# Differential attention heads: the two maps of one key chunk are combined by GpSimd, those of the other by VectorE

### Which function is being tuned?

```python
def differential_attention(q, k, v, lam):
    ...
    def block(args):
        qb, i = args
        sc = jnp.einsum('bqhd,bkhd->bhqk', qb, k) * scale
        ...
        sc = jnp.where(causal, sc, -jnp.inf)
        p = jax.nn.softmax(sc, axis=-1).reshape(b, DIFF_HEADS, 2, Q_BLOCK, s)
        a = p[:, :, 0] - lam * p[:, :, 1]
        return jnp.einsum('bhqk,bkhd->bqhd', a, v)
```

### Which lines change?

The combination for key chunk c = 1 (the four heads' tile t = 1 has it) is made by GpSimd, in two operations: the second map times the ratio, in place, then the first plus the second. VectorE keeps the eight combinations of chunk c = 0. The ratio's last operation now counts up a semaphore of its own, `weighed`, which both engines wait for, and TensorE waits for `pooled` or `combined`, by chunk.

```diff
--- before.py
+++ after.py
@@ -858,7 +858,7 @@
     lambdas, lam_prod, junk = M["lambdas"], M["lam_prod"], M["junk"]
     z, turn_bank, o_bank = C["wide"], C["turn"], C["out_bank"]
 
-    names = ["scored", "gated", "scanned", "differed", "ends_set", "maxed", "bounded", "exped", "weighed", "combined",
+    names = ["scored", "gated", "scanned", "differed", "ends_set", "maxed", "bounded", "exped", "weighed", "combined", "pooled",
              "turned", "evacuated", "applied", "o_copied", "squared", "normed", "mixed", "laid", "mix_hi", "mix_lo",
              "lam_loaded", "lam_ready", "g_loaded", "dve_step", "pool_step"]
     S = {n: sem(n) for n in names}
@@ -963,7 +963,10 @@
                 pe.wait_ge(S["differed"], u["u"] + 1)
                 source = attn[u["u"] % ATTN_RING]
             else:
-                pe.wait_ge(S["combined"], u["u"] - FIRST_DIFF + 1)
+                if u["c"]:
+                    pe.wait_ge(S["pooled"], u["use"] // 2 + 1)
+                else:
+                    pe.wait_ge(S["combined"], u["use"] + 1)
                 source = probs[set_of(u["use"])][:, u["c"], :]
             for half in range(2):
                 if u["u"] == 0:
@@ -1140,12 +1143,13 @@
             else:
                 chain(dve.tensor_copy(total[held], sums[:, 0:4:2]))
             chain(dve.reciprocal(inverse[held], total[held]))
-            chain(dve.scalar_tensor_tensor(out=ratio[held], in0=total[held][:, 0:1], scalar=neg_lam, in1=inverse[held][:, 1:2],
-                                           op0=ALU.mult, op1=ALU.mult))
+            dve.scalar_tensor_tensor(out=ratio[held], in0=total[held][:, 0:1], scalar=neg_lam, in1=inverse[held][:, 1:2],
+                                     op0=ALU.mult, op1=ALU.mult).then_inc(S["weighed"], 1)
 
         def combine(u):
             held = set_of(u["use"])
             first, second = probs[held][:, u["c"], :], probs[held][:, 2 + u["c"], :]
+            dve.wait_ge(S["weighed"], u["use"] + 1)
             dve.scalar_tensor_tensor(out=first, in0=second, scalar=ratio[held], in1=first, op0=ALU.mult, op1=ALU.add)\
                .then_inc(S["combined"], 1)
 
@@ -1187,7 +1191,7 @@
                     (scan if entry["stick"] else maximum)(entry)
                 elif what == "weigh":
                     weigh(entry)
-                elif what == "combine":
+                elif what == "combine" and entry["c"] == 0:
                     combine(entry)
                 elif what == "norm":
                     norm(entry)
@@ -1221,10 +1225,19 @@
             chain(pool.tensor_scalar(var[n % 4][:, used], sum_sq[n % 4][:, used], 1.0 / width, EPS, ALU.mult, ALU.add))
             pool.tensor_tensor(var[n % 4][:, used], var[n % 4][:, used], C["exponent"][:, used], ALU.pow).then_inc(S["normed"], 1)
 
+        def combine(u):
+            held = set_of(u["use"])
+            first, second = probs[held][:, u["c"], :], probs[held][:, 2 + u["c"], :]
+            pool.wait_ge(S["weighed"], u["use"] + 1)
+            chain(pool.tensor_scalar(second, second, ratio[held], None, ALU.mult))
+            pool.tensor_tensor(first, first, second, ALU.add).then_inc(S["pooled"], 1)
+
         for time in range(LAST_TIME + 1):
             for what, entry in events(time):
                 if what == "score" and entry["stick"]:
                     differ(entry)
+                elif what == "combine" and entry["c"]:
+                    combine(entry)
                 elif what == "finish":
                     rstd(entry)
```

### Where does the old version spend its time?

One profiled execution on the slowest core, in us unless ns is written; L12 is line 12 of the kernel. 1 busy time (PEld: TensorE's weight loads), 2 busy tenths in 40 slices (PEclk: granted clock), 3 DMA queues, 4 the chain that ended last, 5 costly groups with the idle time before them and its releaser, 6 DMA issues.

```text
span 829.8 us, 10944 instructions; the slowest of 8 cores (816.7 to 829.8 us)
## 1 busy us (share of the span) xinstructions
PE 764.0 (92%) x4278; PEld 663.5 (80%) x4278; DVE 420.2 (51%) x517; ACT 319.4 (38%) x547; POOL 148.3 (18%) x134
## 2 busy tenths in 40 slices
PE   4777899999999799999997999988987999999995
PEld 3766678888887588888886999877867999999995
DVE  5888962344656200200008788788645554544543
ACT  4564611111111111311124666777554343534441
POOL 4336730012132000000004655201010000000000
PEclk9878999999999999999999999999998999999998
DMA  5884479755656821117993678676361646565521
GB/s 161 236 224 147 126 95 139 196 90 107 112 145 155 206 100 51 51 51 170 242 276 92 145 184 191 128 189 219 110 219 53 201 160 202 174 196 185 184 71 51
DMA packets 63555, 125.22 MB, mean 151 GB/s; under 512 B 6256, under 2 KB 31600, under 8 KB 61456
## 3 DMA queue, kind: packets, MB, share of 16 engines
q1 hardware_dynamic: 61648, 124.01, 56.8%
q10 hardware_dynamic: 1760, 0.36, 0.2%
q0 software_dynamic: 96, 0.14, 0.1%
HBM read 94.71 MB, written 28.61 MB: 149 GB/s over the span
## 4 chain that ended last, share of the span: by engine, by line
PE 58%; DVE 10%; DMA 6%; issue 5%; POOL 3%; ACT 3%; SPq 2%; DVEq 0%; POOLq 0%; ACTq 0%
PE turn L705 9%; PE wide L1358 8%; PE out L705 8%; PE turn L1523 8%; PE wide L672 8%; PE out L1523 8%; PE out L991 3%; PE wide L944 3%; DMA p_swapped<-p_raw 2%; DMA p_wraw<-in_w_qk 2%; DVE a_product L1110 2%; SPq L252 2%; PE turn L976 2%; POOL a_attn L1212 2%; DVE wide L1120 1%
## 5 line engine op out<-in xcount | busy, mean ns | idle before, releaser
L672 PE MATMUL wide<-p_hhi,p_whi 128*128 128x512 f32 x256 | 103.8, 405 | 2.4 <-DVE p_wlo L523 2.4
L672 PE MATMUL wide<-p_hlo,p_whi 128*128 128x512 f32 x256 | 101.8, 398 | 0.0
L672 PE MATMUL wide<-p_hhi,p_wlo 128*128 128x512 f32 x256 | 101.5, 397 | 0.0
L1388 DVE TENSOR_TENSOR f_wlo<-f_wraw,f_whi 128x1024 fp32r<-128x1024 f32 x66 | 77.3, 1220 | 11.1 <-ACT f_whi L1384 11.1
L1212 POOL TENSOR_TENSOR a_attn<-a_product 128x1024 f32<-128x1024 f32 x24 | 45.5, 1894 | 199.2 <-DVE a_product L1110 199.2
L991 PEld LDWEIGHTS out<-a_v,a_attnt 128*128 128x128 f32 x576 | 69.6, 192 | 6.8 <-issue 4.0
L434 ACT ACTIVATE p_out<-p_raw 128x512 fp32r<-128x512 f32 (+1 forms) x40 | 23.3, 585 | 126.8 <-DVE p_raw L576 89.8
L991 PE MATMUL out<-a_v,a_attnt 128*128 128x64 f32 (+1 forms) x576 | 69.1, 273 | 2.5 <-ACT a_attnt L1040 1.4
L944 PE MATMUL wide<-a_k,a_q 128*128 128x512 f32 x192 | 57.4, 426 | 10.2 <-ACT a_probs L1032 6.0
L1384 ACT ACTIVATE f_whi<-f_wraw 128x1024 fp32r<-128x1024 f32 x66 | 66.7, 1050 | 0.0
L672 PEld LDWEIGHTS wide<-p_hhi,p_whi 128*128 128x128 f32 x256 | 49.5, 193 | 14.0 <-DVE p_wlo L523 2.6
(11 more groups left out here) (159 smaller groups left out, 1679.4 us busy)
## 6 DMA issues: line engine op xcount, KB each, us to landing
k_scratch<-p_out SPq DMA_DIRECT2D x32, 512.0 KB, 5.6
a_k<-k_scratch SPq DMA_DIRECT2D x16, 1024.0 KB, 12.3
f_wraw<-in_w_gate SPq DMA_DIRECT2D x22, 512.0 KB, 3.3
f_wraw<-in_w_up SPq DMA_DIRECT2D x22, 512.0 KB, 5.3
f_wraw<-in_w_down SPq DMA_DIRECT2D x22, 512.0 KB, 5.2
p_wraw<-in_w_qk SPq DMA_DIRECT2D x16, 512.0 KB, 7.1
p_xraw<-in_x_all SPq DMA_DIRECT2D x16, 512.0 KB, 5.9
v_scratch<-p_vout SPq DMA_DIRECT2D x32, 256.0 KB, 2.2
```

The lines of the kernel that those rows point to most:

```text
L672: mm = pe.matmul(bank[o % 4][:, 0:w], w_part[s][:, c, :], h_part[:, c, :], start=(c == 0 and i == 0), stop=(c == KC - 1 and i == 2))
L1388: dve.tensor_tensor(w_lo[q % RING][:], w_raw[q % RING][:], w_hi[q % RING][:].bitcast(F32), ALU.subtract).then_inc(S["w_lo"], 1)
```

### How long did it take before?

| | |
|---|---|
| median of 2 runs | 827.05 us (825.84 to 828.26) |
| profiled execution | 831.64 us |
| its span (slowest core, core 2) | 829.8 us; the cores 816.7 to 829.8 us |
| mean granted TensorE clock | 0.966 to 0.973 over the cores |
| busy share of the span | PE 92%, PEld 80%, DVE 51%, ACT 38%, POOL 18% |
| chain that ended last, by engine | PE 58%, DVE 10%, DMA 6%, issue 5%, POOL 3%, ACT 3% |
| 540 to 560 us: busy of 20 us | PE 17.18, DVE 17.28, ACT 14.79, POOL 0.74; granted clock 1.00 |
| combining (DVE, line 1149) | 12 operations, 537.2 to 591.7 us, median 1284 ns |

### Faster or slower?

Run time stayed within half a per cent, up by 0.49%.

| | before | after |
|---|---|---|
| median of the runs | 830.88 us (30 runs) | 833.40 us (31 runs) |
| ratio, with its 95% interval | | 1.0049 [1.0027, 1.0071] |
| on the 827.05 us of before | 827.05 us | 831.1 us (829.3 to 832.9) |
| profiled execution, its span | 831.64 us, 829.8 us | 832.29 us, 830.5 us |
| GpSimd busy | 148.3 us | 168.4 us |

The change makes the kernel about 4 us slower. The stage grew by 5.2 us, of which 5.05 are waits of TensorE; the interval of the whole kernel, 2.2 to 5.9 us, holds that.

A forecast was written before the change was run, and what follows sets the result against it. In the differential heads TensorE was taken as busy almost always, its 5.7 us of waits for exponentials bounding the gain. Three pairs gain about 0.5 us each, the last loses 0.2: 1.3 us faster; forecast 826.0 us, range 823.5 to 829.0.

The forecast's parts named there:

- sum of four small gains and losses: Differential heads: about 0.5 us gained in each of the first three pairs, about 0.2 lost in the last: 1.3 us faster.
- the length of GpSimd's two operations: Combination on GpSimd: sum 1.894 us, product 0.9 to 1.2, with handing over 2.9 to 3.3 us against VectorE's 1.28.
- where VectorE's relief counts: Differential heads: without the combination the chain of maxima and exponentials runs up to 1.28 us earlier, four times.
- The first pair: First differential head: TensorE's turn moves from 539.05 to about 540.5, in idle time before 542.32; gain about 0.5 us.
- The two middle pairs: Second and third differential pairs: a gain of about 0.5 us each.
- The last pair: Last differential pair: map ready at 586.47, turned at 588.93; 2.46 us of slack just takes it; loss about 0.2 us.
- The other side: GpSimd and VectorE slow each other in SBUF: pair over 4.5 us, four turns wait about 1 us each, 831 us; no separate chance.

### Why was the prediction wrong?

The prediction was 826.0 us, 1 us faster (its sum of four small gains and losses gave 1.3); the kernel became about 4 us slower (ratio 1.0049 [1.0027, 1.0071]). GpSimd gets four combinations, one pair of maps of each differential head; "first" to "last pair" count these.

**The main cause, outright.** GpSimd needs 5.27 us for the combined map (2.85 for the product, 2.34 for the sum), where VectorE needed 1.28. From the ratio to TensorE's turn of the map the kernel before leaves 1.9, 4.3, 4.3 and 3.8 us in the four pairs. GpSimd starts 0.1 us after the ratio, so this alone asks for waits of 3.5, 1.1, 1.1 and 1.6 us, 7.3 in all; measured were 3.35, 1.04, 0.98 and 2.01, 7.4 in all. In the first three pairs the length costs at a second place, which ends at the same moment. GpSimd's sum comes so late that it overlaps VectorE's minimum of two numbers and holds it up (2.02, 1.26 and 1.20 us in place of 0.16), so the exponential and the next scores are late. TensorE's waits in the differential stage grew from 7.65 to 12.7 us and the stage from 71.95 to 77.15 us.

**Length or collision: either is enough for most of the loss, and they don't add.** With the combination left out TensorE waited 5.9 us in the stage. With GpSimd's two operations made aside, where nobody waits for them, it waited 11.55 us (collision alone, 5.65 more). With GpSimd clearing a tile for as long and TensorE waiting for it, 10.85 us (length with hardly a collision, 4.95 more). With both, 12.7 us, 6.8 more and not 10.6. Taking away one of the two gives back little: with the minimum turned into a reduction, which GpSimd doesn't hold up, the stage stayed at 77.4 us. Taking away what they have in common gives back all: with GpSimd's part cut to one operation of 2.38 us, the stage took 69.9 us.

Point by point:

- **The step that failed: the length of GpSimd's two operations.** It was put at 2.9 to 3.3 us; it is 5.27. The product was estimated at 0.9 to 1.2 us from the clearing of a tile, which only writes; it took 2.85 us. The Trainium skill, page "GPSIMD Engine Reference", section "4.1 Engine selection", calls one-input operations on GpSimd roughly line-rate; for this product on 1024 fp32 columns the trace does not agree, as it took longer than the two-input sum beside it. The sum was taken at the 1.894 us of a subtraction in the stick-breaking heads and took 2.34. The profile before had nearer rows that were not used, a product and a sum of two tiles of 512 columns:

```profile
L350 POOL TENSOR_TENSOR p_squaresum<-p_squaresum,p_square 128x512 f32<-128x512 f32 x24 | 33.6, 1398 | 18.4 <-ACT p_square L411 16.1
L368 POOL TENSOR_TENSOR p_swapped<-p_swapped,p_sin 128x512 f32<-128x512 f32 x16 | 25.6, 1603 | 129.2 <-DMA p_swapped<-p_raw 129.2
```

  With the same operations on 256 columns (0.90 us the product, 0.86 the sum) they give, as an estimate, 3.0 us for a product of 1024 columns and 2.5 for a sum.
- **A second step that failed: where VectorE's relief counts.** "Without it that chain runs up to 1.28 us earlier", which the sum put at about 0.5 us in each of the first three pairs. With the combinations left out altogether the waits for exponentials fell only from 5.7 to 5.25 us. In the first pair VectorE's next maximum then waited 0.92 us for TensorE's scores, and TensorE's idle time before the next scores fell by 0.27 us, from 2.24 to 1.97. In the second and third the maximum waited 1.53 and 1.45 us for scores and TensorE's waits did not change (0.4 us each). The largest gain, 0.7 us, came in the last pair, where TensorE waited 0.64 us in place of 1.35 for ScalarE's copy of a turned map, and there the sum had a loss. That all waits together fell by 1.75 us (1.3 on core 2), near the 1.5 of the sum's three gains, was luck. In the changed kernel the waits for exponentials fell from 5.7 to 3.1 us, mostly because TensorE came late to them.
- **The first pair.** The turn was to move by 1.5 us, within TensorE's idle time. It came 5.4 us after the ratio where it had come 1.9 us after it, with 3.35 us of waiting.
- **The two middle pairs.** The sum gave them no cost of GpSimd. They waited 1.04 and 0.98 us; with 2.9 to 3.3 us they would have had room.
- **The last pair.** "2.46 us of slack just takes it." It was short by 2.01 us: the map came about 4.0 us later and not 1.7 to 2.0, and TensorE stood at the turn about 0.4 us sooner after the ratio than before.
- **The other side, as it was named.** The prediction's strongest way to a slower kernel had the right condition, two operations of over 4.5 us together, and gave 831 us; 827.05 times 1.0049 is 831.1. That the number fits is partly luck: the four waits of about 1 us were 3.35, 1.04, 0.98 and 2.01, and shorter waits elsewhere made up for part. Its reason was only half right. GpSimd's operations were not slowed by VectorE: on all cores the four products took 2849 to 2857 ns and the four sums 2337 to 2347, whatever VectorE did. They are that long by themselves, and it is VectorE, coming second, that was held up. That a VectorE operation on two single numbers could be held up, and stand in front of an exponential, was not in the sum at all.
- **A rival that it did not name: the new semaphore.** With all combinations back on VectorE behind the same semaphore the stage took 71.8 us, as before.

### What carries over to other kernels?

Before work goes to a slower engine, price each of its operations from a row of that engine with the same inputs, not from one that only writes, and compare the length from release to use with the time that the timeline shows at each place: here 1.9, 4.3, 4.3 and 3.8 us, which one operation of 2.38 us met but for 0.46 us in the first pair (stage 69.9 us) and two of 5.27 us did not (77.15 us). Work taken from an engine gives time back only where that engine does not then wait for something else: look at what its next operation waits for. Then look at what else runs in that stretch: here even VectorE's operations on one or two numbers, with two SBUF inputs or as a copy, were held until GpSimd's sum was over (2.02 and 1.97 us), and what matters is who waits behind them. Where two delays end at the same moment, removing one shows nothing; run each of them alone.

### What did the runs show of the hardware?

- GpSimd multiplied 128 x 1024 fp32 values by a number per partition in 2.85 us, longer than its sum of two such tiles, 2.34 us. Why the subtraction of the stick-breaking heads, with as many columns, takes 1.89 us and one in place on the maps 2.38 stays open.
- Beside a GpSimd operation with two SBUF inputs, VectorE's operations with two SBUF inputs and its small copies were held to its end: the minimum 2.02 us in place of 0.16, the copy of two numbers 1.97 in place of 0.17, and, beside the single subtraction, a combination 3.26 in place of 1.28. Its reduction over two numbers (0.15 us) and its maxima over PSUM (1.22 and 1.23 us) were not.
- Beside the one-input product the combination was held only in part, 2.04 us in place of 1.28, while the product lasted 2.85 us. The page "SBUF — State Buffer" of the Trainium skill, section "SBUF: two separate sides", has the later engine blocked while the earlier one's instruction lasts; for this pair of operations the measured number says less.
- Beside GpSimd's clearing, which only writes, two-input operations of VectorE took their usual time (0.16 and 1.28 us), but small copies did not, up to 1.07 us in place of 0.17 (core 1):

```profile
L1145 DVE COPY small<-small x4: 173/664/1065, 547.5 to 603.5; 128x2 f32<-128x2 f32 x4
```
